# Two-layer diffusion backbone on eight cores: other places for the adaLN weight pieces and for the feed-forward weight casts

## What was changed

- Layer 0's attention does `W` pieces 0 to 23 in place of all 40 (12, 6, 0 and 6 of them in its four chunks, in place of 18, 12, 4 and 6), the first at unit 32 in place of unit 0. Pieces 24 to 39, which belong to layer 1's later modulation, go into the first chunk of layer 1's attention, from its unit 8 on, with two buffers of their own in SBUF.
- In layer 0's attention a job is followed by 1 to 3 free units in place of one, as the number of jobs allows.
- The cast DMAs of layer 1's feed-forward weights are issued in layer 1's attention, one every 4 units, in place of during layer 0's feed-forward; those of layer 0 come every 8 units in place of every 7. The casts of layer 1's input weights stay in layer 0's feed-forward, one per three blocks in place of one per block.
- SyncE loads layer 1's up weights from the start of the fourth chunk on, in place of from the second.
- The last eight `O` pieces take the banks 0, 2, 7 in turn in place of 7, 0, 2. Before an accumulator bank is opened, a user from before the stage is waited for.

```diff
-        WGRP = [range(0, 18), range(18, 30), range(30, 34), range(34, 40)] if l == 0 else [()] * 4
+        WGRP = [range(0, 12), range(12, 18), (), range(18, 24)] if l == 0 else [range(24, 40), (), (), ()]
...
-            lo = u0 + LA + (5 if l == 0 else 12) if ci else u0
+            lo = u0 + LA + (5 if l == 0 else 12) if ci else u0 + (32 if l == 0 else 8)
             u1 -= 20 if ci == 3 else 0
+            span = 4
+            gap = max(1, min(3, (u1 - lo) // max(1, len(seq)) - span)) if l == 0 else 1
             for i, j in enumerate(seq):
...
-                at += span + 1
+                at += span + gap
...
-        self.jbank = {j: (JOBB, 0, 2)[j[2] % 3] if j[:2] == ('O', 3) else JOBB for j in order}
+        self.jbank = {j: (0, 2, JOBB)[j[2] % 3] if j[:2] == ('O', 3) else JOBB for j in order}
...
-                self.wpre.setdefault(self.cstart[1] + 4 * f, []).append(('u', f))
+                self.wpre.setdefault(self.cstart[3] + 3 * f, []).append(('u', f))
...
-    aw = [cut(mem(177, 4096), 8), cut(mem(181, 4096), 8)]
+    aw = [[cut(mem(o, 4096), 8) for o in (177, 181)], [cut(mem(o, 4096), 8) for o in (193, 197)]]
...
                 def open_acc(bb):
+                    if bb in held:
+                        free(e, bb, held.pop(bb))
...
             wsrc = W[l]['wo'].rearrange("(k p) n -> p k n", p=128)
-            if l == 0:
-                ada(0)
-                ada(1)
+            ada(g0)                                   # g0 = (0, 24)[l]
+            ada(g0 + 1)
             for k in range(8):
                 e.dma_start(out=wo[l][:, k, :], in_=wsrc[:, k, :]).then_inc(WO.h, WO.up(l))
...
-                    if j[0] == 'W' and j[1] + 2 < 40:
+                    if j[0] == 'W' and j[1] + 2 < (24, 40)[l]:
                         ada(j[1] + 2)
-                if l == 0 and g % 7 == 6 and issued < 66:
-                    cast(0, issued)
+                if g % (8 if l == 0 else 4) == 3 and issued < 66:
+                    cast(l, issued)
                     issued += 1
...
-                    if l == 0 and ci >= 1:
+                    if l == 0 and ci >= 1 and f % 3 == 2:
                         if issued < 18:
                             e.dma_start(out=wis[issued]...
                             issued += 1
-                        elif issued < 84:
-                            cast(1, issued - 18)
-                            issued += 1
...
-        att_stage(1, 66)
+        att_stage(1, 0)
```

More of the change, by code:

```diff
@@ L484, in __init__ @@
             u0, u1 = self.cstart[ci], self.cstart[ci + 1]
-            lo = u0 + LA + (5 if l == 0 else 12) if ci else u0
+            lo = u0 + LA + (5 if l == 0 else 12) if ci else u0 + (32 if l == 0 else 8)
             u1 -= 20 if ci == 3 else 0
+            span = 4
+            gap = max(1, min(3, (u1 - lo) // max(1, len(seq)) - span)) if l == 0 else 1
             for i, j in enumerate(seq):
                 n = 8 if j[0] == 'O' else 4
-                span = 4
                 at = max(at, lo + i * (u1 - lo) // len(seq))
@@ L1175, in job @@
                         t, c = (k * 4 + i) // 8, (k * 4 + i) % 8
-                        ins = e.matmul(pb[b][:, 2 * t:2 * t + 2], aw[gr % 2][:, c, t * 128:(t + 1) * 128], cTb[:, 2 * c:2 * c + 2], start=(c == 0), stop=(c == 7))
+                        ins = e.matmul(pb[b][:, 2 * t:2 * t + 2], aw[l][gr % 2][:, c, t * 128:(t + 1) * 128], cTb[:, 2 * c:2 * c + 2], start=(c == 0), stop=(c == 7))
                 elif j[0] == 'S':
@@ L1830, in att_stage @@
                 e.dma_start(out=namt, in_=nam_d).then_inc(NAM.h, NAM.up('m'))
-            awaits = {}
+            g0 = (0, 24)[l]
             def ada(gr):
                 b = gr % 2
-                if gr >= 2:
+                if gr >= g0 + 2:
                     j = ('W', gr - 2, 0)
@@ L1838, in ada @@
                 ll, c0 = (0, 2048 + 256 * gr) if gr < 16 else (1, 256 * (gr - 16))
-                e.dma_start(out=aw[b], in_=W[ll]['ada'].rearrange("(c p) n -> p c n", p=128)[:, :, c0:c0 + 256]).then_inc(AWG[b].h, AWG[b].up(gr))
+                e.dma_start(out=aw[l][b], in_=W[ll]['ada'].rearrange("(c p) n -> p c n", p=128)[:, :, c0:c0 + 256]).then_inc(AWG[b].h, AWG[b].up(gr))
             wsrc = W[l]['wo'].rearrange("(k p) n -> p k n", p=128)
-            if l == 0:
-                ada(0)
-                ada(1)
+            ada(g0)
+            ada(g0 + 1)
             for k in range(8):
@@ L1858, in att_stage @@
                 for j in A.done_at.get(g, []):
-                    if j[0] == 'W' and j[1] + 2 < 40:
+                    if j[0] == 'W' and j[1] + 2 < (24, 40)[l]:
                         ada(j[1] + 2)
-                if l == 0 and g % 7 == 6 and issued < 66:
-                    cast(0, issued)
+                if g % (8 if l == 0 else 4) == 3 and issued < 66:
+                    cast(l, issued)
                     issued += 1
-            if l == 0:
-                while issued < 66:
-                    cast(0, issued)
-                    issued += 1
+            while issued < 66:
+                cast(l, issued)
+                issued += 1
         def ffn_stage(l):
@@ L2067, in xload @@
                 if l == 0 and s == 3:
-                    for w in (38, 39):
+                    for w in (22, 23):
                         e.wait_ge(FULL[JOBB].h, FULL[JOBB][l, ('W', w, 0)])
```

## The computation

```python
def ada_modulation(cond, w, b):                       # w: 1024 x 6144
    return jnp.split(jax.nn.silu(cond) @ w + b, 6, axis=-1)

def trunk_layer(x, xc, cond, cond_ctx, p, layer_idx, rows, cols, need_ctx):
    sh1, sc1, g1, sh2, sc2, g2 = ada_modulation(cond, p['ada_w'], p['ada_b'])
    ...                                               # the same for the context tokens
    h = rms_norm(x, p['norm1_g']) * (1 + sc1) + sh1
    o, oc = mixer(h, hc, p, ...)                      # in-projection, two kinds of heads, out-projection
    x = x + g1 * o
    x = x + g2 * swiglu(rms_norm(x, p['norm2_g']) * (1 + sc2) + sh2, w_gate, w_up, w_down)
    ...                                               # context: the same, in layer 0 only
for i in range(2):                                    # 2048 latent + 256 context tokens, width 1024
    x, xc = trunk_layer(...)
```

## The kernel as it stood

| | before |
|---|---|
| median of 3 runs | 2786.8 us (2779.58 to 3098.09) |
| the profiled execution | 2786.41 us, span 2784.9 us, core 3 |
| PE, ACT, DVE, POOL busy | 84%, 48%, 33%, 19% |
| granted TensorE clock, mean of each core | 0.948 to 0.955 |
| span of each core | 2757.1 to 2784.9 us |
| software DMA queue (q0) | 163744 packets, 76.35 MB, 24.4% of 16 engines' span |

### Its profile

The page is one execution under the profiler, slowest core; times in us unless marked ns, Lnnn a source line. Parts: engine busy times, 40 slices in busy tenths (PEclk is TensorE's granted clock), DMA queues, the critical chain, the costliest instruction groups (busy, mean ns, idle before and its releaser), DMA issues.

```text
span 2784.9 us, 39853 instructions; the slowest of 8 cores (2757.1 to 2784.9 us)
## 1 busy us (share of the span) xinstructions
PE 2351.1 (84%) x11872; PEld 983.1 (35%) x11872; DVE 931.6 (33%) x1586; ACT 1328.0 (48%) x1829; POOL 531.7 (19%) x553
## 2 busy tenths in 40 slices
PE   0677737888888899999997788888888879999999
PEld 0222312333333344444455334222222224444444
DVE  2555613233223423222222565223233342323221
ACT  0445638878778711111111565887777771111110
POOL 3443111111101010211212698000000001010000
PEclk9989969899999999999998999999999999999999
DMA  9776479888755594977759541323212246223111
GB/s 176 157 146 130 87 134 146 124 135 128 127 109 118 149 298 102 109 141 121 106 123 176 129 117 58 56 54 90 78 52 75 74 122 209 72 57 95 50 53 53
DMA packets 315501, 315.78 MB, mean 113 GB/s; under 512 B 132064, under 2 KB 215136, under 8 KB 314592
## 3 DMA queue, kind: packets, MB, share of 16 engines
q1 hardware_dynamic: 151552, 236.88, 30.1%
q0 software_dynamic: 163744, 76.35, 24.4%
HBM read 324.06 MB, written 88.08 MB: 148 GB/s over the span
## 4 chain that ended last, share of the span: by engine, by line
PE 63%; ACT 9%; DMA 8%; issue 8%; DVE 5%; SPq 4%; POOL 2%; ACTq 0%; DVEq 0%; POOLq 0%; PEldq 0%; PEld 0%
PE ps L1235 23%; PE ps L1249 11%; PE ps L1145 10%; ACT arena L1360 6%; PE ps L1168 4%; PE ps L1111 4%; PE ps L1107 3%; PE ps L1151 3%; DMA arena<-xT 2%; PE ps L1035 2%; DMA arena<-l_ada_w 2%; DMA arena<-xs 2%; PE ps L1017 1%; SPq L1953 1%; SPq L1941 1%
## 5 line engine op out<-in xcount | busy, mean ns | idle before, releaser
L1360 ACT ACTIVATE arena<-ps 128x1024 bf16<-128x1024 f32 (+2 forms) x784 | 757.6, 1000 | 245.9 <-PE ps L1107 99.2
L1235 PE MATMUL ps<-arena 128*128 128x512 bf16 (+1 forms) x3168 | 647.8, 367 | 2.1 <-DVE arena L1590 2.1
L1145 PE MATMUL ps<-arena 128*128 128x512 bf16 (+6 forms) x1712 | 494.6, 377 | 35.4 <-DVE arena L1669 23.3
L1235 PEld LDWEIGHTS ps<-arena 128*128 128x128 bf16 x3168 | 309.8, 98 | 339.2 <-issue 3.5
L1438 ACT ACTIVATE arena<-ps 128x512 bf16<-128x512 f32 (+1 forms) x198 | 113.5, 573 | 497.3 <-PE ps L1235 497.1
L1249 PE MATMUL ps<-arena 128*128 128x512 bf16 (+1 forms) x1584 | 332.3, 374 | 18.8 <-DVE arena L1724 13.2
L1713 DVE TENSOR_TENSOR arena<-ps,arena 128x512 bf16<-128x512 f32 (+1 forms) x198 | 130.9, 661 | 501.0 <-PE ps L1235 472.8
L1035 PE MATMUL ps<-arena 128*128 128x512 bf16 (+1 forms) x936 | 217.1, 381 | 68.3 <-DVE arena L953 42.6
L880 POOL TENSOR_TENSOR arena<-arena 128x512 bf16<-128x512 f32 (+1 forms) x120 | 119.2, 1001 | 694.9 <-DMA arena<-xs 337.9
L1249 PEld LDWEIGHTS ps<-arena 128*128 128x128 bf16 x1584 | 157.6, 100 | 193.8 <-issue 24.0
L1107 PE MATMUL ps<-arena 96*128 96x512 bf16 (+1 forms) x592 | 194.8, 413 | 35.0 <-ACT arena L1360 30.0
(11 more groups left out here) (124 smaller groups left out, 2037.3 us busy)
## 6 DMA issues: line engine op xcount, KB each, us to landing
arena<-xs SPq DMA_DIRECT2D x288, 256.0 KB, 3.8
arena<-xT SPq DMA_DIRECT2D x96, 256.0 KB, 5.5
arena<-l_ada_w POOLq DMA_DIRECT2D x48, 512.0 KB, 8.8
xs<-arena SPq DMA_DIRECT2D x96, 256.0 KB, 2.3
wg_s<-l_ffn_w_gate POOLq DMA_DIRECT2D x44, 256.0 KB, 7.7
wu_s<-l_ffn_w_up POOLq DMA_DIRECT2D x44, 256.0 KB, 8.4
wd_s<-l_ffn_w_down POOLq DMA_DIRECT2D x44, 256.0 KB, 7.1
arena<-wg_s SPq DMA_DIRECT2D x44, 256.0 KB, 9.0
```

Of the source, the lines that this page charges most:

```text
L1145: ins = e.matmul(pb[bb][:, c0:c1], v, p_, start=begin, stop=fin, skip_group_check=True)
L1235: ins = e.matmul(pb[b][:, 0:N], w[:, f, c * 128:(c + 1) * 128], h[:, c, 0:N], start=(c == 0), stop=(c == 7))
L1360: e.activation(dst, src, AF.Exp, scale=SC[kind]).then_inc(FREE_A[b0].h, FREE_A[b0].up((l, 'u', g)))
```

## Measured

Faster: a run takes 1.6% less time than it did.

The changed kernel takes 2740.41 us (median of 20 runs) where the kernel before takes 2783.35 us in the same runs. The ratio is 0.9839, with a 95% interval from 0.9824 to 0.9853: about 45 us less. In some executions the cores of one die ran at a lower clock and the kernel took some per cent longer; the ratios, and the times given for the experiments, leave those executions out (the changed kernel takes 2736.07 us over its other twelve). The profiled execution took 2740.87 us, its slowest core is core 6 with a span of 2739.3 us.

What follows compares the result with a forecast made beforehand. TensorE and ScalarE were taken to share the limit in both attentions, TensorE to be busy throughout the feed-forward. 2787 - 75 (first attention) + 37 (second attention) = about 2749 us, 8 in 10 between 2712 and 2790.

Steps and rivals of the forecast that it cites:

- Modulation pieces wait for their weights at the start of the first attention, 48.8 us, and the later start saves 45 of it: First attention's start: starting the pieces later takes away most of their 48.8 us wait for weights, about 45 us.
- Wider gaps save 20 of the 35 us that jobs wait for VectorE to empty their bank: First attention: wider gaps let VectorE empty the job bank before the next piece; 20 of 35 us counted, ScalarE being close.
- The pieces that leave are worth 10 us of TensorE work: First attention: sixteen of 40 pieces leave, 16 of 40.4 us of TensorE work, worth about 10 us after a discount.
- The feed-forward gains nothing, TensorE is busy 99.38 of 100 us there: Feed-forward: losing its casts gains nothing, since TensorE is busy 99.38 of 100 us with DMA share at 0.92.
- The second attention pays 37 us, because pieces and casts fill the queue in its first chunk: Second attention, first chunk: about 12 us of piece work and 25 us of weight waits in a full queue, about 37 more.

## Looking back

### Why the prediction was right in its sum and wrong in two of its steps

The prediction said 2749 us, 38 less than before; the kernel takes 2740.41 us, about 45 less. Main cause of the gain: the first attention has fewer small jobs between its units, farther apart, so that TensorE waits less for the PSUM bank that they share and for their weights. The stage is 56 us shorter (mean of eight cores), and with all forty pieces put back 38.5 us of that were gone. The feed-forward's last chunk no longer waits behind the weight casts, which gives 25 us more. The second attention gives 33 us back, because pieces (the small jobs that compute the modulation, 256 columns of its weight each) and casts meet in its first chunk.

**Modulation pieces wait for their weights at the start of the first attention, 48.8 us, and the later start saves 45 of it.** This step failed. The wait did fall: the changed kernel waits 23.6 us in all for these weights, 16.6 of them in the second attention. But with the first piece put back to unit 0 (a unit is two score tiles and their exponential) and all else as changed, that wait was 36.7 us again, and the first chunk took 151.9 us, against 150.3 in the changed kernel and 144.9 to 145.9 in three further runs that have this chunk unaltered. So the late start is worth 2 to 7 us, not 45. The sum took a wait for a cost. The late start packs the same twelve pieces closer, and of what the first 32 units gain (75 to 53 us) the next 68 lose most (77 us, to between 92 and 97). What helped is that there were fewer: with the first piece at unit 0 the chunk took 174.7 us with 18 pieces and 151.9 with 12, nearly 4 us for each (the casts came at every 7th unit in the one and at every 8th in the other). Whether a piece costs this by the bank or by the DMA traffic of its load was not separated in this chunk. With all forty pieces kept in the stage, the late start and the slower casts together made it 17 us shorter than before; the two were not tried apart.

**Wider gaps save 20 of the 35 us that jobs wait for VectorE to empty their bank.** The mechanism was right, and was shown: with the 16 output jobs of the third chunk back at every fifth unit in place of every 5.75, and no piece beside them, TensorE's wait for the bank went from 5.4 to 17.6 us and the chunk from 126.8 to 141.0 us. Its size was too small. The sum left a row out, 12.8 us in which output jobs wait for the bank behind another output job, so it was 48 us and not 35; the changed kernel has 23 us left over its whole span. The second and third chunks are 16 us shorter each. In the third, 14 of these are the spacing; in the second, which lost six pieces too, spacing and number were not separated. And the spacing does not come from the new gap expression, which changes no job's place, but from the pieces that left.

**The pieces that leave are worth 10 us of TensorE work.** Mis-sized, because work was priced where spacing and loads count. Putting all forty back cost the first attention 38.5 us (606.3 against 567.8), about 2.4 us for each of sixteen pieces of 1 us. A part of this is the wait for the bank of the step before, which the sum had in a term of its own.

**The feed-forward gains nothing, TensorE is busy 99.38 of 100 us there.** This step failed, by 25 us. The row was from the middle of the stage. In the last chunk, of 256 tokens, blocks go by twice as fast, and one cast per block filled the DMA engines (share 1.07 to 1.18). Loads that take 2.5 us took 17 and 12, and a store between them 11, and TensorE stood still behind them. With the casts put back, the time from the last gate/up product to the last down product went from 20.5 to 42.1 us.

**The second attention pays 37 us, because pieces and casts fill the queue in its first chunk.** The stage, the cause and nearly the size were right: it pays 33, all in that chunk. Its parts were not what the sum had, 12 us of work and 25 of waits for weights. On the slowest core the waits for weights are 16.6 us, 9.7 us more are waits behind the differential heads' copies, and 11 us are matmuls at a lower clock. The runs showed more than the step said. Casts alone cost the chunk nothing (125.6 us against 125.8), pieces alone 9 us (134.4), both together 33 (158.6). With the casts begun at the second chunk, it took 137.3 us and the kernel 2712.93 to 2727.33 us.

So the first attention gave 56 us where 75 were forecast, the feed-forward 25 where none were, and the two errors nearly cancel; that the sum came out close is luck. The three parts are also no sum: late start, moved casts and moved pieces, each undone alone, left kernels of 0.9826, 0.9824 and 0.983 to 0.985 of before, none clearly slower than the changed one at 0.9839. What each part gains is paid back: by the late start within its own chunk, by the casts and by the pieces where the two meet. The new order of PSUM banks at the end of the stage and the later loads of the up weights were not undone by themselves; from the last exponential of an attention stage to the first gate product the kernels differ by 0.4 us in the first and 1.7 us in the second.

### What to carry to other kernels

Before a wait is booked as a gain, ask what the work that waited will do later. Small jobs that share one buffer can cost more by their spacing than by their work (14 us in one chunk here for three quarters of a unit), so spread them over all of the stage that is free. Background DMAs that come once per loop step come faster when the step gets shorter. Look at the short last chunk, not only at the middle of the stage, and keep them out of stretches where something waits for a load just issued. A stretch in which each of two streams fits need not hold both: measure it with each alone and with both.

### What the runs showed of the hardware

- The DMA share alone did not tell what a transfer pays. At 0.65 with casts alone, copies of 128 KB took 2.3 us, as at 0.21; at 0.66 with the loads of the pieces alone they took 4.3 us, and at 0.94 with both 6.3 us. In a chunk with casts at twice the rate and no pieces they took 4.6 us at 0.95.
- Nor did it tell what a chunk pays. A share of 0.95 cost 4 us in one chunk (144.4 us against 140.8), and 0.94 cost 24 us in another, beside the pieces (158.6 against 134.4). At the end of the feed-forward, at a share of 1.07 to 1.18, loads of the kind that take 2.5 us took 17 and 12 us.
- Stalls came with a lower clock. The second attention's first chunk had a granted clock of 0.96 and 114.3 us of TensorE time for its products with pieces alone, and 0.84 and 125.4 us with casts beside them: 11 of the 30 us more on that core are slower matmuls, not waits. "TensorE: Matmul & The Clock Gate" of the Trainium skill, Part 1, under "What's actually happening", says that the array's clock follows how busy TensorE has been lately, with 1.2 and 2.4 GHz as its two levels. The traces agree: the lowest clock, 0.51, stands in the slice after two in which TensorE was busy 3.29 and 4.78 of 10 us.
